# Rotary turns and index weights moved from VectorE's shuffle and a shared slab to TensorE matmuls

**Trace summary.** How to read it: one execution, slowest core, us unless ns; L and a number is a source line. 1 busy time by engine, 2 the same in 40 slices (tenths; PEclk the granted TensorE clock), 3 DMA queues, 4 the chain that set the end, 5 groups by cost and what they waited for, 6 DMA issues and landing times. The chain is left out here.

```text
span 2247.5 us, 36913 instructions
## 1 busy us (share of the span) xinstructions
PE 2000.2 (89%) x14774; PEld 1695.9 (75%) x14774; DVE 1309.5 (58%) x1935; ACT 945.0 (42%) x1473; POOL 717.9 (32%) x382
## 2 busy tenths in 40 slices
PE   6999988798799997798999887688899979999797
PEld 4777644565677775598999666588679979999684
DVE  3779645432788887402999566565431157877402
ACT  4333258523787876521222453224333143332322
POOL 2443300231121211143444155321035425555341
PEclk8999989999899999899999988798889999999899
DMA  4222210122899998023223113210132212222231
GB/s 175 86 80 88 73 40 1 38 85 84 335 340 368 337 354 302 28 94 114 95 94 125 47 38 106 44 27 19 40 109 90 85 54 89 94 94 86 66 103 38
DMA packets 88338, 256.42 MB, mean 114 GB/s; under 512 B 26176, under 2 KB 27344, under 8 KB 87424
## 3 DMA queue, kind: packets, MB, share of 16 engines
q1 hardware_dynamic: 84448, 244.23, 31.8%
q0 software_dynamic: 3744, 10.11, 1.3%
HBM read 235.43 MB, written 18.87 MB: 113 GB/s over the span
## 5 line engine op out<-in xcount | busy, mean ns | idle before, releaser
L1481 DVE TENSOR_TENSOR moe_wlo<-moe_ring,moe_whi 128x1024 fp32r<-128x1024 f32 x198 | 234.6, 1221 | 51.4 <-ACT moe_whi L1477 49.2
L520 PE MATMUL acc<-h_xhi,h_whi 128*128 128x264 f32 x816 | 235.6, 289 | 18.4 <-DVE h_xlo L455 12.4
L520 PE MATMUL acc<-h_xlo,h_whi 128*128 128x264 f32 x816 | 234.1, 287 | 0.0
L520 PE MATMUL acc<-h_xhi,h_wlo 128*128 128x264 f32 x816 | 233.9, 287 | 0.0
L1477 ACT ACTIVATE moe_whi<-moe_ring 128x1024 fp32r<-128x1024 f32 x198 | 205.3, 1058 | 58.5 <-DMA moe_ring<-moe_slabs 37.5
L520 PE MATMUL acc<-ff_xhi,ff_whi 128*128 128x258 f32 x704 | 200.9, 285 | 9.2 <-DVE ff_xlo L455 9.2
L520 PE MATMUL acc<-ff_xhi,ff_wlo 128*128 128x258 f32 x704 | 199.9, 284 | 0.0
L520 PE MATMUL acc<-ff_xlo,ff_whi 128*128 128x258 f32 x704 | 199.8, 284 | 0.0
L394 POOL TENSOR_TENSOR h_wlo<-ring,h_whi 128x1024 fp32r<-128x1024 f32 x51 | 122.5, 2403 | 194.7 <-ACT h_whi L386 194.7
L520 PEld LDWEIGHTS acc<-h_xhi,h_whi 128*128 128x128 f32 x816 | 156.7, 192 | 20.1 <-POOL h_wlo L394 16.7
L1915 DVE SCALAR_TENSOR_TENSOR acc<-cp,par,acc 128x528 f32<-128x528 f32 x232 | 159.2, 766 | 0.0
(11 more groups left out here) (495 smaller groups left out, 5168.7 us busy)
## 6 DMA issues: line engine op xcount, KB each, us to landing
ring<-slabs SPq DMA_DIRECT2D x213, 512.0 KB, 3.4
moe_ring<-moe_slabs SPq DMA_DIRECT2D x198, 512.0 KB, 5.2
tok_rows<-h_tok SPq DMA_DIRECT2D x5, 512.0 KB, 4.3
h_spill<-x2r SPq DMA_DIRECT2D x1, 2112.0 KB, 6.6
v_spill<-rw_v SPq DMA_DIRECT2D x1, 2112.0 KB, 7.9
y_spill<-cp SPq DMA_DIRECT2D x8, 264.0 KB, 4.6
rw_v<-v_spill SPq DMA_DIRECT2D x1, 2112.0 KB, 8.1
x2r<-h_spill SPq DMA_DIRECT2D x1, 2112.0 KB
```

The costliest lines, as they stand in the source:

```text
L520: mm = nc.tensor.matmul(acc[j][0:rows, s, 0:t1 - t0], wp[:, at:at + rows], xp[:, t0:t1], start=(k == 0 and m == 0), stop=(k == kt - 1 and ...
L1481: tensor_tensor(wlo[u % AHEAD][:, :], ringm[u % AHEAD][:, :], whi[u % AHEAD][:, :].bitcast(F32), ALU.subtract).then_inc(w_lo[u % 2], 1)
```

**Starting point.**

| What | Value |
|---|---|
| Median of 3 runs | 2249.33 us (2242.51 to 2252.79) |
| Profiled execution, its own time | 2249.33 us |
| Its span | 2247.5 us |
| TensorE busy | 89% of the span |
| VectorE busy | 58% |
| ScalarE busy | 42% |
| GpSimd busy | 32% |
| TensorE's mean granted clock | 0.938 of full |

**Reference program.**

```
h = rmsnorm(x, norm_mix_g);  proj = h @ w_in
(c_q, c_kv, k_r, q_b, k_b, v_b, q_i, k_i, w_i, g_a, g_b) = split(proj)
q_a = rmsnorm(c_q) @ w_uq  (8 heads, 64 + 32 columns);  last 32 columns of each head: rope
k_a = [rmsnorm(c_kv) @ w_uk, rope(k_r)];  v_a = rmsnorm(c_kv) @ w_uv
q_b, k_b, q_i, k_i: rope on the first 16 of the 64 columns of each head
indexed_sparse_attention(q_b, k_b, v_b, q_i, k_i, w_i * 8 ** -0.5, top_k)
```

**Modification.** The swap is done by a matmul with a constant 128x128 (or 96x96) matrix of 0, 1 and -1 in plain fp32 instead of the shuffle; the sign moves from the sine table into the matrix. The result lies in the second half of PSUM banks 0 and 1 in turn, from where VectorE multiplies it with the sines. `w_i` leaves the k_r slab: its 1024x8 weights come with the parameters, and four groups of 8 plain fp32 matmuls (stationary: 128 tokens of h, moving: 8 columns) make it after v_b. `w_i` is scaled by ScalarE per group, after the copy of v_b's group. The slabs of v_b are no longer in `tile_loop`; ScalarE converts them after it.

```diff
-    ("ln2_g", 8), ("ln2_b", 8), ("router", 8 * 40), ("meta", 8 * META),
+    ("ln2_g", 8), ("ln2_b", 8), ("router", 8 * 40), ("w_i", 64), ("meta", 8 * META),
...
-CONST1 = [("mean384", P), ("mean256", P), ("cos64", T1), ("sin64", T1),
+CONST1 = [("mean384", P), ("mean256", P), ("rot64", P), ("rot96", P), ("cos64", T1), ("sin64", T1),
...
-         "k_r": blocks(np.concatenate([part[8], np.zeros((D, 64 - HEADS), w_in.dtype), part[2]], 1), width=96),
+         "k_r": blocks(w_in[:, o[2] - 64:o[3]], width=96),
...
-            def rotated(dve, swapped, sined, cosed, roped, i, x, kind, prod):
-
+            def rotate(pe, turned, bank_free, i, x, kind):
                 rows = 96 if kind else P
-                nc.vector.stream_shuffle(prod[i % 2][0:rows, :], x, SWAP96 if kind else SWAP64).then_inc(swapped, 1)
-                dve.wait_ge(swapped, i + 1)
-                nc.vector.tensor_tensor(prod[i % 2][0:rows, :], prod[i % 2][0:rows, :],
+                if i >= 2:
+                    pe.wait_ge(bank_free, i - 1)
+                rot = k1("rot96" if kind else "rot64")
+                nc.tensor.matmul(acc[i % 2][0:rows, 1, :], rot[0:rows, 0:rows], x, start=True, stop=True).then_inc(turned, 1)
+
+            def rotated(dve, turned, sined, cosed, roped, i, x, kind, prod):
+                rows = 96 if kind else P
+                dve.wait_ge(turned, i + 1)
+                nc.vector.tensor_tensor(prod[i % 2][0:rows, :], acc[i % 2][0:rows, 1, :],
                                         k1("sin96" if kind else "sin64", T1)[0:rows, :], ALU.mult).then_inc(sined, 1)
...
-                            elif i == KR + 2:
-                                pe.wait_ge(roped, KR - FIRST_ROPE + 1)
-                                for tok in range(4):
-                                    mm = nc.tensor.transpose(acc[0][:, 1, 8 * tok:8 * tok + 8], kr[0:8, tok * P:(tok + 1) * P],
-                                                             k0("ident")[0:8, 0:8])
-                                mm.then_inc(wi_ready, 1)
+                            else:
+                                pe.wait_ge(tile_out, i + 1)
+                                rotate(pe, turned, sined, i - FIRST_ROPE, dests[i], i == KR)
...
+                        pe.wait_ge(tile_out, NT)
                         for k in range(KD):
...
-                                if k == 0:
-                                    pe.wait_ge(tile_out, i - 3)
...
-                            elif k % 2:
+                            if k % 2:
                                 slab_done(mm, n)
+                            if k == 0:
+                                late(NT - 1)
+                        pe.wait_ge(sined, NT - FIRST_ROPE)
+                        pe.wait_ge(c_root, 2)
+                        for tok in range(4):
+                            for k in range(KD):
+                                o = PCOL["w_i"] + 8 * k
+                                mm = nc.tensor.matmul(acc[tok][:, 1, 0:8], h[:, k, tok * P:(tok + 1) * P],
+                                                      par[:, o:o + 8], start=(k == 0), stop=(k == KD - 1))
+                            mm.then_inc(v_ready, 1)
...
-                            if i == KR + 4:
-                                act.wait_ge(wi_ready, 1)
-                                nc.scalar.activation(wi[:, :, :], acc[0][:, 1, 0:32].rearrange("p (t n) -> p t n", t=4), ACT.Copy,
-                                                     scale=HEADS ** -0.5)
-
-                        tile_loop(act, w, [(name, KD, dict(SLAB_COUNTS)[name]) for name in in_names + ["v_b"]],
-                                  lambda i: take(i) if i < NT else None)
-                        for i in range(NT, NT + 4):
-                            act.wait_ge(v_ready, i - NT + 1)
-                            nc.scalar.activation(vb[:, i % 4, :], acc[i % 4][:, 0, :], ACT.Copy)
+
+                        tile_loop(act, w, [(name, KD, dict(SLAB_COUNTS)[name]) for name in in_names], take)
+                        w.all_act(act, ["v_b"])
+                        for tok in range(4):
+                            act.wait_ge(v_ready, tok + 1)
+                            nc.scalar.activation(vb[:, tok, :], acc[tok][:, 0, :], ACT.Copy)
+                            nc.scalar.activation(wi[:, tok, :], acc[tok][:, 1, 0:8], ACT.Copy, scale=HEADS ** -0.5)
...
-                    pe_tiles(pe, None, "w_uq", 3, HEADS, lambda k: cc[:, k, :], T1, up_ready, up_out, rows=96)
-                    pe_tiles(pe, None, "w_uk", 2, HEADS, lambda k: cc[:, 3 + k, :], T1, up_ready, up_out, rows=64, first=8)
+                    def late_rope(i):
+                        if 0 <= i < 8:
+                            pe.wait_ge(up_out, i + 1)
+                            rotate(pe, turned, sined, i, qa[0:96, i, :], 1)
+
+                    pe_tiles(pe, None, "w_uq", 3, HEADS, lambda k: cc[:, k, :], T1, up_ready, up_out, rows=96,
+                             then=lambda i: late_rope(i - 1))
+                    pe_tiles(pe, None, "w_uk", 2, HEADS, lambda k: cc[:, 3 + k, :], T1, up_ready, up_out, rows=64, first=8,
+                             then=lambda i: late_rope(i - 1))
+                    pe.wait_ge(up_out, 16)
                     n = SLAB0["w_uv"]
                     slab_wait(pe, n)
                     for tok in range(4):
-                        pe.wait_ge(up_out, 13 + tok)
```

More of the change, by code:

```diff
@@ L99 @@
 EPS_RMS, EPS_LN, EPS_GN = 0, 1, 2
-def swap(half):
-    return [i + half if i < half else i - half if i < 2 * half else i for i in range(32)]
-SWAP64, SWAP96 = swap(8), swap(16)
 def shape_constants():
@@ L126, in rotation @@
         half = rot // 2
-        cos, sin = np.ones((P, T1), f), np.zeros((P, T1), f)
+        m, cos, sin = np.zeros((P, P), f), np.ones((P, T1), f), np.zeros((P, T1), f)
         inv = (f(500000.0) ** (-np.arange(half, dtype=f) * f(2.0) / f(rot))).astype(f)
@@ L131, in rotation @@
             for i in range(half):
-                for r, sign in ((s + i, f(-1)), (s + i + half, f(1))):
-                    cos[r], sin[r] = np.cos(ang[:, i]), sign * np.sin(ang[:, i])
-        return cos, sin
+                m[s + i + half, s + i] = -1.0
+                m[s + i, s + i + half] = 1.0
+                for r in (s + i, s + i + half):
+                    cos[r], sin[r] = np.cos(ang[:, i]), np.sin(ang[:, i])
+        return m, cos, sin
     for name, starts, rot in (("64", (0, 64), 16), ("96", (64,), 32)):
-        cos, sin = rotation(starts, rot)
+        m, cos, sin = rotation(starts, rot)
+        c1[:, C1["rot" + name]:][:, :P] = m
         c1[:, C1["cos" + name]:][:, :T1] = cos
@@ L237, in lay_out @@
     cols["router"] = r.reshape(8, P, 40).transpose(1, 0, 2).reshape(P, -1)
+    cols["w_i"] = part[8].reshape(8, P, 8).transpose(1, 0, 2).reshape(P, -1)
     cols["meta"] = a["meta_tokens_2"].reshape(META, 8, P).transpose(2, 1, 0).reshape(P, -1)
@@ L789, in attention_part @@
                 c_sq, c_summed, c_root, c_inv = sem("c_squared", True), sem("c_summed", True), sem("c_rooted", True), sem("c_inverted", True)
-                swapped, sined, cosed, roped = sem("in_swapped", True), sem("in_sined", True), sem("in_cosed", True), sem("in_roped", True)
-                wi_ready = sem("wi_ready", True)
+                turned, sined, cosed, roped = sem("in_turned", True), sem("in_sined", True), sem("in_cosed", True), sem("in_roped", True)
                 with block() as b:
@@ L824, in _ @@
                                 hi, lo = w.wait(pe, n)
-                            for i in range(NT, NT + 4):
-                                tok = i % 4
-                                if k == 0:
-                                    pe.wait_ge(tile_out, i - 3)
+                            for tok in range(4):
                                 for m, (xp, wp) in enumerate(((hx.hi, hi), (hx.lo, hi), (hx.hi, lo))):
@@ L832, in _ @@
                                                           start=(k == 0 and m == 0), stop=(k == KD - 1 and m == 2))
[L833 to L836, removed]
-                            elif k % 2:
-                                slab_done(mm, n)
+                            if k % 2:
+                                slab_done(mm, n)
+                            if k == 0:
[8 more added lines that the diff above has]
+                            mm.then_inc(v_ready, 1)
                     @b.scalar
@@ L875, in _ @@
                         for i in range(NT - FIRST_ROPE):
-                            dve.wait_ge(tile_out, FIRST_ROPE + i + 1)
-                            rotated(dve, swapped, sined, cosed, roped, i, dests[FIRST_ROPE + i], FIRST_ROPE + i == KR, prod)
+                            rotated(dve, turned, sined, cosed, roped, i, dests[FIRST_ROPE + i], FIRST_ROPE + i == KR, prod)
                             if i == 5:
@@ L984, in attention_part @@
             up_ready, up_out, va_ready = sem("up_ready", True), sem("up_out", True), sem("va_ready", True)
```

(5 more changed lines are left out.)

**Estimate beforehand.** The prediction took TensorE to bound the kernel. Projection 12.6 - 0.6 + 3.2 + 1.7 + 6.9 + 0.15 = 24.0 us and up block 7.7 gave +31.7 on 2249.3: 2281 us, range 2269 to 2295.

**Effect.** Slower: a run takes 1.6% more time than it did.

The changed kernel takes 2290.8 us (median of 4 runs, 2283.6 to 2296.0); the kernel before took 2251.1 us beside it (4 runs, 2242.5 to 2255.4). The ratio is 1.0165, 95% interval 1.0137 to 1.0194: 1.65% slower, +37 us. These two medians are 39.7 us apart; the ratio fits the median over all 37 executions of the changed kernel on record, 2287.7 us. The prediction was 2281 us.

The account below looks back on a forecast made before the run.

Parts of the forecast that it names:

- the rival in which the clock falls in w_i: Projection: clock falls during w_i or stays low behind it, 5.9 us plus about 2 for logits: 2289 us, chance 0.18.
- TensorE as the bound: Projection, gates and up block: time added to TensorE delays the end; time taken from VectorE gives nothing.
- Rotations: Projection, tiles 5 to 18: 14 rotations by matmul at 0.90 us each on TensorE, +12.6 us.
- The up block: Up block: 8 rotations at 0.86 us, +6.9, and 0.8 for w_uv waiting on copies: 7.7 us.
- w_uv's wait: End of the up block: w_uv waits for all 16 copies instead of the 13th, +0.8 us.
- Stall ahead of v_b: End of projection: v_b's first matmul waits for its late-converted slab, 4.1 less 0.9 under a rotation, +3.2 us.
- The low clock behind it: After the stall ahead of v_b: clock at half rate for 3.4 us, +1.7 us, bounds 0 and 3.4.
- the mis-sized term: w_i behind v_b: 64 instructions at 0.1075 us, full clock, +6.9 us; upper bound 12.8 at half clock.
- The rival's 2 us for the logits: Logits behind w_i: in the rival with w_i's clock falling (chance 0.18), they run at half rate, about 2 us more.
- VectorE late: Projection after k_r: VectorE's sine product comes late for rotation 8, 0.9 us once: 2282 us, chance 0.08.

Follow-up runs that it names:

- the run with 128 columns: The changed kernel with each w_i matmul reading 128 parameter columns instead of 8, the other 120 never read: 2286.0 us, ratio 1.0173.
- the turns alone: The changed kernel with w_i again from k_r's slab by four transposes and v_b's slabs converted ahead, rotations still by matmul: 2271.5 us, ratio 1.0102.
- w_i alone: The kernel before with only w_i made anew, by 32 matmuls of 8 columns behind v_b, no transposes: 2263.4 us, ratio 1.0045.

**Why the prediction was right, and where it was not.**

The direction and the mechanism were right, one term was not. The time lies 10 us above the forecast and next to the rival in which the clock falls in w_i (2289 us), which had 0.18. Only 4.6 of the 10 us stand where the change is (36.3 against 31.7), nearly all in w_i; the rest stands in stretches whose instructions are the same, or is scatter between executions. That the time meets the rival's is in part chance: of its 7.9 us, about 4 came.

- **TensorE as the bound: right.** The 16 us of shuffles came off VectorE, and with products of two SBUF tiles that were held less often, 27 us in all; none of it gave anything back, and the landmarks moved by what TensorE was given.
- **Rotations: right.** Pitch 6.34 us; 12.5 us alone, where 12.6 was forecast. The up block gave +7.9 for 7.7, and w_uv's wait is 0.68 us, where 0.8 was forecast.
- **Stall ahead of v_b: right, 0.5 too small.** 3.7 us instead of 3.2. Three lo's took 7.87 us, 2.62 each, where the earlier trace rows had 2.40; VectorE's rotation of tile 17, with a sum of two SBUF tiles, ran beside the first. The low clock behind it cost 1.5 of the 1.7 forecast here; in the run with 128 columns it didn't come at all.
- **w_i: the mis-sized term.** Forecast 6.9, measured 11.2 us, +4.3. With the clock up such streams took 7.3 us (128 columns) and 4 x 1.85 = 7.4 (8 columns, in four groups, each with its own tail), so up to 0.4 is the last matmul's tail, which I had left off, and some 4 us are the clock. I had both prices in the earlier trace rows and took the router's, since during its stream the clock was 1.00. But those 28 instructions lasted 3 us, and w_i's 64 last over twice as long; the fall came 2.7 to 5.6 us into the stream. The 750 short matmuls of the earlier trace rows were no better a neighbour: nearly all have 32 to 128 columns and a stationary operand of 64x64.
- **The rival's 2 us for the logits: did not come.** The clock was low far into them, but from the first gate slab's hi to the first gate's copy it took 207.55 - 190.41 = 17.1 us, as before (179.83 - 162.70). Before had a low clock there too; but the turns alone, with the clock up all through, took 17.1 us as well. Only where the low clock came late, on the last 14 logits matmuls (w_i's groups between v_b's), was it 18.2. So TensorE sets the end of that stretch, and not its first part.
- **VectorE late: did not come.** All 14 sine products in the projection, with one operand in PSUM, took 682 to 693 ns. Most of them ran while GpSimd was idle, so they say little; but one lay wholly inside a lo, and the product of two SBUF tiles behind it was held:

```profile
119.41 2.85 POOL L390 TENSOR_TENSOR in_wlo<-ring,in_whi 128x1024 fp32r<-128x1024 f32 x1 [3.94 <-ACT in_whi L382]
```

```profile
119.92 0.68 DVE L770 TENSOR_TENSOR gb<-acc,c 128x512 f32<-128x512 f32 x1
120.52 2.29 DVE L772 TENSOR_TENSOR qb<-qb,c 128x512 f32<-128x512 f32 x1
```

The Trainium skill has GpSimd contend with VectorE where that has two SBUF inputs (GPSIMD Engine Reference, section "Specifications"). The trace agrees: in the kernel before, the two sine products that started inside a lo, with both operands in SBUF, took 2.44 and 2.12 us, and here the one inside a lo took 0.68.

The Trainium skill says that the array's gate goes by how busy the array has been lately, and that the low clock is the default (TensorE: Matmul & The Clock Gate, "What's actually happening"). At the stall the trace agrees: the clock fell at 153.5 us, while TensorE stood idle. It adds that the busy figure of a profile row can't stand for that: the clock was 0.50 in a stretch with 8.00 of 8.00 us busy.

**The sum of the parts.** Turns 12.5 + 7.9, w_i alone 8.9, stall and its clock 6.2 less the 0.9 that a rotation covers, and 1.65 because w_i's clock fell earlier in the changed kernel (11.20 - 9.55): 36.3 us, which is the staged 28.34 + 7.94, and beside the +37 us of the ratio. The profiled execution's other 7 us stand in stretches with the same instructions. In the changed kernel's second profile the last stretch was 0.5 us shorter than before, not 3.3 longer, so those 3.3 us are scatter between executions; of attention's 4.0 us, 2.1 came again. Over the ten profiles the attention stretch goes from 179.8 us at clock 0.90 (before, and the turns alone) to 183.8 at 0.84. The two profiles of the changed kernel differ in it by 1.9 us. These rows are of before, the turns alone and after:

```profile
306.30:486.10 179.80, 146.96 (x825) 97.29 (x826) 88.61 (x296) 110.75 (x348) 24.32 (x10) 0.90 0.11 33
```

```profile
326.60:506.40 179.80, 146.96 (x825) 97.28 (x826) 88.62 (x296) 110.70 (x348) 24.36 (x10) 0.90 0.10 33
```

```profile
342.00:525.80 183.80, 152.96 (x825) 100.78 (x826) 88.70 (x297) 110.79 (x348) 24.36 (x10) 0.84 0.10 32
```

Why the clock is lower there in one kernel's profile than in another's stays open; no run was made that shifts this stretch alone. A one-pass form of the rotation (a rounded or split operand) was not tried either.

**What to carry to other kernels.**

Where TensorE is the bound, work that leaves another engine for it costs its full price, however elegant: here 0.90 us a turn against a shuffle that was free. Price a matmul stream by a neighbour that is alike in length as well as in shape, and look at its granted clock, not at its busy share: full occupancy doesn't mean full rate. Taking a stage's first slab out of the look-ahead costs one whole conversion chain, less what TensorE still has to do (3.7 us here), and may cost more in clock (1.5 us here).

**What the runs showed of the hardware.**

- A stream of 64 plain fp32 instructions (128x128 stationary, 8 columns moving, TensorE and its weight loads busy throughout) fell from 2.4 to 1.2 GHz 2.7, 3.3, 4.5 and 5.6 us after its start in four profiles of three kernels. Groups of 16 (1.85 us) among v_b's matmuls did not, nor did 64 with 128 columns.
- An instruction of 128 columns costs about as much as one of 8 at the full clock: 7.31 us for 64 against 4 x 1.85 = 7.4 us. At half clock one of 8 columns takes some 0.21 us.
- The same 3.68 us of idle time ahead of v_b came with a low clock in three profiles and not in a fourth.
